# Splitting the weights of four projection units of the second layer into high and low parts

## What was changed

In the second layer the 256 tokens' activations `hT` are split into high and low parts (`in_x`), and the weights of units 8 to 11 too (`in_hi`, `in_lo`), in halves of four contraction steps. Each product of these units becomes three float32r products. The high parts of the second pair of units (10, 11) use the buffers of the first pair's (8, 9), so the halves of the two units of a pair are issued alternately: 8 first half, 9 first half, 8 second half, 9 second half. The gate columns that rode along in the first half of unit 9 now go into its second half.

```diff
+        in_hi = [over_sb(f"in_hi{q}", a, 0, [P, HS, 512]) for q, a in enumerate(("sc", "cv"))]
+        in_lo = [nc.alloc_sbuf_tensor_at(f"in_lo{i}", [P, KT, 512], F32R, offset=place_of["ring0"] + 4 * i * MIX)
+                 for i in range(3)]
+        in_x = [over_sb(f"in_x_{n}", a, 0, [P, KT, L]) for n, a in (("hi", "yT"), ("lo", "lnb"))]
...
# PE, unit()
-                if i < 6:
+                if l and i in SPLIT_UNITS:
+                    pe.wait_ge(d_x, 2 * TT + part + 1)
+                    pe.wait_ge(d_ul, 4 * NC_FF + 2 * (i // 10) + half + 1)
...
+                    for k in range(HS * half, HS * (half + 1)):
+                        for j in (k,) if i == 8 else (2 * k - KT, 2 * k - KT + 1) if with_gates and half else ():
+                            mm(bank[4][:, part * 16:(part + 1) * 16], hT[:, j, t], gw[:, j, :], start=(j == 0), stop=(j == KT - 1))
+                        w2 = (in_hi[half][:, k % HS, :], in_lo[s][:, k, :])
+                        for n, (a, c) in enumerate(SPLIT):
+                            ins = mm(b[:, :], in_x[a][:, k, t], w2[c], start=(k == 0 and n == 0),
+                                     stop=(k == KT - 1 and n == 2))
+                    if i == 9 and half == 0:
+                        ins.then_inc(d_up, 1)
+                elif i < 6:
...
# PE, mix_1()
                 unit(1, 8, 0)
                 s5_in(1, 0, 4)
+                unit(1, 9, 0)
                 unit(1, 8, 1)
-                unit(1, 9, 0)
                 unit(1, 9, 1)
                 unit(1, 10, 0)
+                unit(1, 11, 0)
                 unit(1, 10, 1)
-                unit(1, 11, 0)
+                unit(1, 11, 1)
                 unit(1, 1, 0)
-                unit(1, 11, 1)
                 unit(1, 1, 1)
...
# ACT, mix_1()
                 take_unit(1, 0)
+                ac.wait_ge(d_up, 4 * NC_FF + 1)
+                in_w_hi(2, 0)
                 take_unit(1, 8)
+                ac.wait_ge(pj, 12 + POS[9] + 1)
+                in_w_hi(2, 1)
                 take_unit(1, 9)
...
# ACT, before the second layer's mixer, after evacuate_h(2)
+                    for q in range(2):
+                        in_x_hi(q)
+                        in_w_hi(1, q)
...
# DVE, mix_1()
                 s5_tile_products(1, 0)
                 s5_tile_scan(1, 0)
+                in_w_lo(2, 0)
                 s5_tile_rotate(1, 0)
                 s5_tile_products(1, 1)
+                in_w_lo(2, 1)
                 s5_tile_scan(1, 1)
...
# DVE, the new subtractions, and where the first four stand
+            def in_x_lo(t):
+                ve.wait_ge(d_mh, 2 * NC_FF + t + 1)
+                tt(in_x[1][:, :, t * P:(t + 1) * P], hT[:, :, t * P:(t + 1) * P],
+                   in_x[0][:, :, t * P:(t + 1) * P].bitcast(F32), ALU.subtract).then_inc(d_x, 1)
+            def in_w_lo(j, q):
+                b, _ = win_use(1, j)
+                ve.wait_ge(d_uh, 4 * NC_FF + 2 * (j - 1) + q + 1)
+                k = slice(HS * q, HS * (q + 1))
+                tt(in_lo[b][:, k, :], win[b][:, :].rearrange("p (k n) -> p k n", k=KT)[:, k, :],
+                   in_hi[q][:, :, :].bitcast(F32), ALU.subtract).then_inc(d_ul, 1)
...
                     ve.wait_ge(ht_ready, 12)
+                    for q in range(2):
+                        in_x_lo(q)
+                        in_w_lo(1, q)
                     mix_1()
```

More of the change, by code:

```diff
@@ L48 @@
 SPLIT_SLOT = 1
+SPLIT_UNITS = (8, 9, 10, 11)
 FF_SLOTS = (2, 3, 0)
@@ L707, in unit @@
                 w = win[s][:, :].rearrange("p (k n) -> p k n", k=KT)
-                if i < 6:
+                if l and i in SPLIT_UNITS:
+                    pe.wait_ge(d_x, 2 * TT + part + 1)
+                    pe.wait_ge(d_ul, 4 * NC_FF + 2 * (i // 10) + half + 1)
+                    gw = W("gate_w").rearrange("p (k n) -> p k n", k=KT)
+                    t = slice(part * P, (part + 1) * P)
+                    for k in range(HS * half, HS * (half + 1)):
[8 more added lines that the diff above has]
+                elif i < 6:
                     c = (2 * part + half) * P
@@ L1626, in split_up, with in_x_hi, in_w_hi @@
                 act(ex_up_hi[:, HS * q:HS * (q + 1), :], wt[:, HS * q:HS * (q + 1), :], ACT.Copy).then_inc(e_uh, 1)
+            def in_x_hi(t):
+                ac.wait_ge(ht_ready, 12)
+                act(in_x[0][:, :, t * P:(t + 1) * P], hT[:, :, t * P:(t + 1) * P], ACT.Copy).then_inc(d_mh, 1)
+            def in_w_hi(j, q):
+                b, v = win_use(1, j)
+                ac.wait_ge(win_in[b], v)
+                act(in_hi[q][:, :, :], win[b][:, :].rearrange("p (q k n) -> p q k n", q=2, k=HS)[:, q], ACT.Copy
+                    ).then_inc(d_uh, 1)
             def ff_up_hi(u, w):
```

## The computation

```python
D_MODEL, SEQ, DEPTH = 1024, 256, 2

def token_mixer(h, w_in, w_out, ...):
    proj = h @ w_in                       # (256 x 1024) @ (1024 x 3088)
    p_ret, p_s5, p_hy, p_ml = jnp.split(proj, [...], axis=-1)
    y = jnp.concatenate([retention_mixer(p_ret, ...), s5_mixer(p_s5, ...),
                         hyena_mixer(p_hy, ...), mlstm_mixer(p_ml, ...)], axis=-1)
    return y @ w_out

def reference(x, ...):
    h = layer_norm(x, ...)
    for l in range(DEPTH):
        mix = token_mixer(h, w_in[l], w_out[l], ...)
        h = layer_norm(DN_ALPHA * h + mix, ...)
        f = swiglu(h, ...) if l % 2 == 0 else moe_swiglu(h, ...)   # dense, then top 2 of 8 experts
        h = layer_norm(DN_ALPHA * h + f, ...)
    return h
```

## Baseline

| | us |
|---|---|
| Time, median of 3 runs | 1553.95 (1552.69 to 1554.55) |
| The profiled execution's own time | 1552.64 |
| Its span in the trace | 1550.8 |
| PE busy in the span | 1518.4 (98%) |
| DVE busy in the span | 1306.9 (84%) |
| ACT busy in the span | 971.2 (63%) |
| Stretch 416 to 511 us: PE busy, DVE busy, ACT busy, of 95.00 | 94.58, 92.34, 16.78 |
| Share of the chain that ended last on PE, on DVE | 88%, 9% |

### Its profile

One profiled execution on the slowest core, in us unless ns is written; L12 is line 12 of the kernel. 1 busy time (PEld: TensorE's weight loads), 2 busy tenths in 40 slices (PEclk: granted clock), 3 DMA queues, 4 the chain that ended last, 5 costly groups with the idle time before them and its releaser, 6 DMA issues.

```text
span 1550.8 us, 18174 instructions
## 1 busy us (share of the span) xinstructions
PE 1518.4 (98%) x7382; PEld 1209.3 (78%) x7382; DVE 1306.9 (84%) x1378; ACT 971.2 (63%) x1005; POOL 94.5 (6%) x55
## 2 busy tenths in 40 slices
PE   7998999999999999999999999999999999999997
PEld 5666589989667667888888888888888888888885
DVE  8899667666599778888888889888888988889887
ACT  6342465645112537777777777777777777777775
POOL 0111000000021110000100100100100100100100
PEclk9999999999999999999999999999999999999999
DMA  8322645653442469999999999999999999999991
GB/s 346 116 101 82 236 163 213 265 198 112 190 163 82 159 258 364 377 381 371 387 373 373 387 372 381 380 381 374 378 382 378 373 386 388 384 395 367 397 363 46
DMA packets 45083, 458.39 MB, mean 296 GB/s; under 512 B 4792, under 2 KB 5048, under 8 KB 11840
## 3 DMA queue, kind: packets, MB, share of 16 engines
q1 hardware_dynamic: 39504, 438.78, 71.6%
q0 software_dynamic: 3264, 12.06, 2.8%
q10 hardware_dynamic: 2224, 6.31, 1.1%
HBM read 444.01 MB, written 13.12 MB: 295 GB/s over the span
## 4 chain that ended last, share of the span: by engine, by line
PE 88%; DVE 9%; ACT 1%; issue 1%; DMA 0%; SPq 0%; DVEq 0%
PE bank L1243 39%; PE bank L1272 20%; PE bank L1096 8%; PE bank L1106 4%; PE bank L919 4%; PE bank L719 3%; PE bank L711 2%; PE bank L1251 2%; PE bank L851 1%; PE bank L610 1%; DVE ring L2186 1%; DVE cv L1996 1%; DVE ring L2200 1%; DVE ring L2168 1%; DVE ring L2169 1%
## 5 line engine op out<-in xcount | busy, mean ns | idle before, releaser
L2358 DVE TENSOR_TENSOR ring_lo<-ring,ex_up_hi 128x2048 fp32r<-128x2048 f32 x224 | 513.1, 2291 | 63.0 <-ACT ex_up_hi L1626 61.5
L1626 ACT ACTIVATE ex_up_hi<-ring 128x2048 fp32r<-128x2048 f32 x224 | 429.0, 1916 | 105.2 <-PE bank L1243 105.2
L1243 PE MATMUL bank<-ex_up_hi,ex_x_hi 128*128 128x512 f32 x896 | 361.4, 403 | 2.5 <-DVE ring_lo L2358 1.6
L1243 PE MATMUL bank<-ring_lo,ex_x_hi 128*128 128x512 f32 x896 | 350.6, 391 | 0.0
L1243 PE MATMUL bank<-ex_up_hi,ex_x_lo 128*128 128x512 f32 x896 | 349.5, 390 | 0.0
L2516 DVE TENSOR_TENSOR ring_lo<-ring,ex_w_hi 128x2048 fp32r<-128x2048 f32 x111 | 253.2, 2281 | 0.0
L1774 ACT ACTIVATE ex_w_hi<-ring 128x2048 fp32r<-128x2048 f32 x111 | 211.5, 1906 | 0.0
L1243 PEld LDWEIGHTS bank<-ring_lo,ex_x_hi 128*128 128x128 f32 x896 | 168.2, 188 | 36.2
L1243 PEld LDWEIGHTS bank<-ex_up_hi,ex_x_hi 128*128 128x128 f32 x896 | 168.4, 188 | 34.7 <-DVE ring_lo L2358 2.7
L1243 PEld LDWEIGHTS bank<-ex_up_hi,ex_x_lo 128*128 128x128 f32 x896 | 168.8, 188 | 31.0
L1272 PE MATMUL bank<-ex_w_hi,ex_mid_hi 128*128 128x512 f32 x448 | 174.7, 390 | 0.0
(11 more groups left out here) (377 smaller groups left out, 1956.1 us busy)
## 6 DMA issues: line engine op xcount, KB each, us to landing
ring<-moe SPq DMA_DIRECT2D x112, 2048.0 KB, 9.0
ring<-moe SPq DMA_DIRECT2D x112, 1024.0 KB, 9.2
ring<-ffn SPq DMA_DIRECT2D x11, 3072.0 KB, 10.8
win<-w_in SPq DMA_DIRECT2D x12, 2048.0 KB, 11.8
win<-w_out SPq DMA_DIRECT2D x4, 2048.0 KB, 8.0
lnb<-ln SPq DMA_DIRECT2D x4, 1024.0 KB, 5.8
tab<-yT ACTq DMA_DIRECT2D x8, 512.0 KB, 5.4
ring<-tab SPq DMA_DIRECT2D x1, 3072.0 KB, 10.5
```

The source lines that it names most:

```text
L1243: ins = mm(b[:, :], ex_x[x % 3][x_][:, k, :], (ex_up_hi, lo)[w_][:, k, :], start=(k == 0 and m == 0), stop=(k == KT - 1 and m == 2))
L1626: act(ex_up_hi[:, HS * q:HS * (q + 1), :], wt[:, HS * q:HS * (q + 1), :], ACT.Copy).then_inc(e_uh, 1)
L2358: tt(ring_lo[s][:, half], ring[s][:, half], hi.bitcast(F32), ALU.subtract).then_inc(e_ul, 1)
```

## Timing with the edit

The kernel needs nearly the same time, 0.27% more.

| | before | after |
|---|---|---|
| Time, median of 7 runs of each, us | 1553.62 (1552.26 to 1555.02) | 1558.64 (1556.13 to 1559.31) |
| Ratio after to before, 95% interval | | 1.0027 (1.0018 to 1.0036) |
| The profiled execution's own time, us | 1552.64 | 1556.13 |
| Its span, us | 1550.8 | 1554.3 |
| DVE busy in the span, us | 1306.9 | 1318.5 |

The kernel became slower, by 2.8 to 5.6 us by the interval. The profiled executions differ by 3.5 us. From the first write of `hT` to the point where PE takes over the difference is 3.65 us, so all of it arises there. The stages behind take the same time: PE's first expert product comes at 579.95 us before and at 583.59 after, 68.01 us behind that point in both.

The account below looks back on a forecast made before the run. VectorE was taken to bound the stretch from 416 to 511 us: 4.6 us added less 0.7 us saved is 3.9, less perhaps half a microsecond of waits, about 3.4 us slower: 1557.4 us, range 1554.0 to 1560.5.

Parts of the forecast that it names:

- the step on which the sign hung: From 416 to 511 us VectorE sets the time, busy 92.34 of 95.00 us, though TensorE also runs almost without a gap.
- The way out that the forecast named: If TensorE really paces VectorE up to 458 us, 5.6 us come back, near 1549 us; faster by over 0.2%: chance 0.09.
- the saving on TensorE: Three float32r products take 0.68 us instead of 0.86 us per old product; over 32 products 5.6 us saved.
- the first half of unit 8: Its four products alone stand before VectorE's first S5 product, so 0.7 us of the time saved reaches VectorE.
- the first four subtractions: On VectorE after hT is ready: 6.9 us, ending about 9 us later, inside 14.8 us of idle time, costing nothing.
- the other two: VectorE subtractions for units 10 and 11, between S5 tiles without idle time: 2 x 2.29 = 4.6 us.
- ScalarE's copies for these two: Ready in time for units 10 and 11, since TensorE finishes the halves freeing the buffers before VectorE arrives.
- The sum: At TensorE's takeover at 511.94 us: 4.6 - 0.7 = 3.9 us later, all passed on to the end.
- The vanished waits: VectorE's waits for TensorE that disappear, taking perhaps half a microsecond off the added time.

## Looking back

### Why the prediction was right

The main cause of the slowdown is two VectorE subtractions of 2.3 us each, for the weights of units 10 and 11, that were put between S5 tiles where VectorE has no idle time. What counts is the way from the first write of `hT`, the second layer's input, to the point where TensorE takes over from VectorE (511.94 us in the old kernel, 515.58 in the new); it grew from 110.73 to 114.38 us. With the two subtractions taken out, and TensorE given idle products in its waits so that its clock stays up, it falls to 110.06 us, against 114.36 with idle products and the subtractions; put alone into the old kernel, they lengthen it from 110.73 to 115.85 us.

- That VectorE and not TensorE sets the time there was the step on which the sign hung, and it held. TensorE did get ahead (its next S5 input was ready to go at 444.3 us, against 449.64 us in the old kernel), and then waited 4.08 us for VectorE. The way out that the forecast named, a time near 1549 us because TensorE paces the stage, did not happen: even with the subtractions gone and the clock held up, the saving on TensorE was worth 0.67 us (5.6 us off the 1553.95 measured before would in fact be 1548.4). The chain of the old trace does run on TensorE up to 458 us, but VectorE, from its first S5 product on, waited only 0.9 us in all for others: two chains of nearly the same length ran side by side, so a shorter one on TensorE could win no more than the other allowed.
- That of TensorE's saving only the first half of unit 8 helps, by 0.7 us, held: VectorE's first S5 product moved from 415.97 to 415.25 us.
- That the first four subtractions cost nothing held: they ended by 412.87 us, inside a hole of 14.8 us ahead of the first S5 product, and 2.4 us of it were left.
- That the other two cost 4.6 us held: they took 2.29 and 2.35 us, with no idle time before either, and the subtractions of this shape elsewhere in the trace average 2291 ns. The Trainium skill, "VectorE: DVE Perf Modes", section on the TRN2 errata, gives (N + 151)/0.96 ns for a float32 addition of two tensors with N elements per partition; for 2,048 that is 2291 ns, and the trace agrees for these subtractions.
- That ScalarE's copies for these two would be ready in time held, the second by luck: that copy ended at 428.35 us, and VectorE's subtraction began at 428.48.
- The sum was 3.9 us less about half a microsecond; the hand-over came 3.65 us later and the profiled span is 3.5 us longer. The vanished waits were smaller than assumed: 0.9 us of waits became 0.7. The median moved by 5.0 us, with an interval of 2.8 to 5.6. The profiled execution of the new kernel is the fastest of its seven, and the fastest executions of the two kernels differ by 3.87 us (1552.26 and 1556.13). The rest is within the spread of about 3 us that executions of either kernel have, and its cause stays open, since no trace shows one of the longer executions of the new kernel. In the traces of two other kernels 2.5 to 2.8 us arose ahead of `hT`, where the change has no part. The lowered clock behind TensorE's wait added nothing in the traces: filling that wait with idle products brought the granted clock from 0.57 to 1.00 in the stretch from 448 to 456 us and left the hand-over where it was (114.36 against 114.38 us).
- What the forecast left out is that lowered clock. It did no harm here because TensorE had slack behind its wait. It is the reason why taking the subtractions out is not enough: without idle products in TensorE's wait the hand-over came only 0.85 us earlier (113.53 us after `hT`), since TensorE waited 4.0 us for S5 tiles ahead of its next product on them, its clock fell to half, and VectorE then waited 4.0 us for results of the slow TensorE. With that one wait filled the hand-over came at 110.06 us.

### What to carry to other kernels

Before moving work from one full engine to another, ask which of the two is waited for in that stretch: here most of a saving of 5.6 us on TensorE came back as a wait, while nearly all of the 4.6 us added to VectorE were paid. Of two engines that are both full, the chain that ended last shows only one, and the waits of the other tell how far behind it was. Work added to the loaded engine was free in a hole that the trace shows, as the four subtractions ahead of the first S5 product were. When an experiment takes out a suspected cost and the time hardly moves, look for a second cost that the first had hidden before dropping the theory; here the two subtractions alone gave 0.85 us, and 4.3 us once TensorE's clock was held up.

### What the runs showed of the hardware

In the second layer's S5 stretch, each of the three TensorE waits of about 4 us that were not filled was followed by a stretch at half clock. In the new kernel the granted clock was 0.50 between 448.4 and 454 us after 4.08 us of waiting; in the new kernel without the two subtractions it was 0.50 or 0.51 from 452 to 460 us and 0.71 over the next 4 after a wait of 4.0 us; in the old kernel with the two subtractions it was 0.61 over the stretch from 460 to 464 us after 3.6 us. These are full speed (2.4 GHz) and half of it (1.2 GHz), mixed where a stretch holds both. The first two of these places, filled with 128-column idle products, showed 1.00. The Trainium skill, "TensorE: Matmul & The Clock Gate", part 1, describes these two states and an idle engine as the cause of the lower one, and the traces agree. Shorter waits were followed by it in some executions: behind waits of 1.0 and 0.7 us between 134 and 138 us the clock was 0.50 from 138 to 142 us in two of the six profiled executions, and 1.00 in the others.

What was not expected is that the price depends on where the slow stretch falls: 2.3 us lost on one group of 16 products (5.89 against 3.62 us) changed nothing at the point where TensorE takes over in the new kernel, and a longer fall one wait later cost 113.53 - 110.06 = 3.47 us in the new kernel without the two subtractions.
